# Late norm-sum matmuls in two stages, and the w_up restaging moved from stage B2 to stage B1

### Which function is being tuned?

```
h = rms_norm(x, pre_mix_g);  z = h @ w_in              # 1024 -> 2048
zb, zc, zx, zu = split(z, 512)
y_conv = zb * dwconv3(zc * zx, conv_w)
y_ssm  = s5_mixer(zu, ...)                             # forward and backward scan, gelu, y * sigmoid(y @ w_glu + b_glu)
y = concat(rms_norm(y_conv, gn_conv), rms_norm(y_ssm, gn_ssm)) @ w_out
x = x + rms_norm(y, post_mix_g)
h = rms_norm(x, pre_ffn_g)
up = dwconv3(h @ w_up, ffn_conv_w) + ffn_conv_b        # 1024 -> 5632
x = x + rms_norm((silu(up[..., :2816]) * up[..., 2816:]) @ w_down, post_ffn_g)
```

### Which lines change?

In A and in B2 the matmuls with a matrix of ones, which sum the squares for a norm, are issued later: in A they wait in a list and come after the fourth matmul group of the next tile, together with the rsqrt, the scaling and the store (c4); in B2 they are a pipeline stage of their own, one tile later, and the scaling comes one more tile later. The buffers of the squares go from 4 to 8, ycA from 1 to 2 and y2 from 2 to 3. The restaging of w_up (load with a cast to bf16, store in another layout) moves from B2's first eight tiles to B1's first eight steps: one buffer instead of two, the load on the GpSimd queue at the start of a step, the four stores on the ScalarE queue at its end.

```diff
@@ phase_A
-        yc = sb("ycA", [128, 4, 512], F32)
-        sq = [sb("sqA%d" % i, [128, 512], BF16) for i in range(4)]
+        ycs = [sb("ycA%d" % i, [128, 4, 512], F32) for i in range(2)]
+        sq = [sb("sqA%d" % i, [128, 512], BF16) for i in range(8)]
...
         def c3(i, f):
-            S.act(sq[f][:], yc[:, f, :], AF.Square, rk=["ycA_%d" % f])
-            S.mm(ps_s[:], c.onesb[:], sq[f][:], start=(f == 0), stop=(f == 3), inc=True)
+            yc = ycs[i % 2]
+            q_ = sq[(i % 2) * 4 + f]
+            S.act(q_[:], yc[:, f, :], AF.Square, rk=["ycA%d_%d" % (i % 2, f)])
+            pe_late.append(lambda: S.mm(ps_s[:], c.onesb[:], q_[:], start=(f == 0), stop=(f == 3), inc=True))
+            if f == 3:
+                pe_late.append(lambda: c4(i))
...
-            it.append(lambda: c4(i))
...
                 if m >= 1:
                     evac(m - 1)
+                if m == 3:
+                    while pe_late:
+                        pe_late.pop(0)()
@@ s5_main
+        wst = sb("wupstB", [128, 2 * DFF], BF16)
...
             def step(t):
                 g, h = t, t - 1
                 gv, hv = g < NIT, h >= 0
+                if t < 8:
+                    S.dma("pool", "wupstB", wst[:], c.w_up[t * 128:(t + 1) * 128, :])
...
                 if hv:
                     S.dma("pool", "ygst", c.yg_d[qh, :, s0h:s0h + Lh], yg[:, 0:Lh], writes=[("yg_d", qh, s0h)])
+                if t < 8:
+                    S.dma_split("act", "wupwrB", c.wup_d[:, :, t, :].rearrange("m p c -> p m c"),
+                                wst[:].rearrange("p (m c) -> p m c", c=128), 1, 4, writes=["wup_d"])
@@ phase_B2
-        y2 = [sb("y2_%d" % i, [128, 4, 512]) for i in range(2)]
-        sq = [sb("sqB%d" % i, [128, 512], BF16) for i in range(4)]
+        y2 = [sb("y2_%d" % i, [128, 4, 512]) for i in range(3)]
+        sq = [sb("sqB%d" % i, [128, 512], BF16) for i in range(8)]
...
-        wst = [sb("wupst%d" % i, [128, 2 * DFF], BF16) for i in range(2)]
...
-            if i < 8:
-                S.dma("pool", "wupst%d" % (i % 2), wst[i % 2][:], c.w_up[i * 128:(i + 1) * 128, :])
...
-            if i < 8:
-                S.dma_split("pool", "wupwr%d" % (i % 2), c.wup_d[:, :, i, :].rearrange("m p c -> p m c"),
-                            wst[i % 2][:].rearrange("p (m c) -> p m c", c=128), 1, 4, writes=["wup_d"])
...
             for m in range(4):
-                S.act(sq[m][:], y2[i % 2][:, m, :], AF.Square, rk=["y2_%d_%d" % (i % 2, m)])
-                S.mm(ps_s[i % 2][:], c.onesb[:], sq[m][:], start=(m == 0), stop=(m == 3), inc=True)
+                S.act(sq[(i % 2) * 4 + m][:], y2[i % 3][:, m, :], AF.Square, rk=["y2_%d_%d" % (i % 3, m)])
             load(i + 3)
+
+        def st1b(i):
+            for m in range(4):
+                S.mm(ps_s[i % 2][:], c.onesb[:], sq[(i % 2) * 4 + m][:], start=(m == 0), stop=(m == 3), inc=True)
...
-        pipeline(NTI, [st0, st1, st2])
+        pipeline(NTI, [st0, st1, st1b, st2])
```

More of the change, by code:

```diff
@@ L391, in c2 @@
             s = i % 2
+            yc = ycs[i % 2]
             S.stt(acc[f][:], pbuf[s][:, f, 0:512], cw[:, f, 0:1], acc[f][:], ALU.mult, ALU.add)
             S.stt(acc[f][:], pbuf[s][:, f, 2:514], cw[:, f, 2:3], acc[f][:], ALU.mult, ALU.add)
-            S.tt("dve", yc[:, f, :], acc[f][:], zbb[s][:, f, :], ALU.mult, wk=["ycA_%d" % f])
+            S.tt("dve", yc[:, f, :], acc[f][:], zbb[s][:, f, :], ALU.mult, wk=["ycA%d_%d" % (i % 2, f)])
         def c3(i, f):
-            S.act(sq[f][:], yc[:, f, :], AF.Square, rk=["ycA_%d" % f])
-            S.mm(ps_s[:], c.onesb[:], sq[f][:], start=(f == 0), stop=(f == 3), inc=True)
+            yc = ycs[i % 2]
+            q_ = sq[(i % 2) * 4 + f]
[3 more added lines that the diff above has]
+                pe_late.append(lambda: c4(i))
         def c4(i):
             t0 = tiles[i][0]
+            yc = ycs[i % 2]
             rsqrt_act(S, rst[:], ps_s[:], 1.0 / DC, var[:], c.epsc[:])
@@ L405, in c4 @@
                 S.stt(yn[:, ff, :], yc[:, ff, :], gnc[:, ff:ff + 1], rst[:], ALU.mult, ALU.mult,
-                      rk=["ycA_%d" % ff, "gnc", "rstA"])
+                      rk=["ycA%d_%d" % (i % 2, ff), "gnc", "rstA"])
             S.dma("pool", "ycnst%d" % (i % 2), c.ycat_d[0:4, :, t0:t0 + 512].rearrange("f p t -> p f t"), yn[:],
@@ L413, in conv_items @@
             fn = {"c1": c1, "c2": c2, "c3": c3}
-            it = [(lambda k=k, f=f: fn[k](i, f)) for (k, f) in order]
-            it.append(lambda: c4(i))
-            return it
+            return [(lambda k=k, f=f: fn[k](i, f)) for (k, f) in order]
+        pe_late = []
         load_x(0)
@@ L807, in step @@
                     S.dma("pool", "ygst", c.yg_d[qh, :, s0h:s0h + Lh], yg[:, 0:Lh], writes=[("yg_d", qh, s0h)])
+                if t < 8:
+                    S.dma_split("act", "wupwrB", c.wup_d[:, :, t, :].rearrange("m p c -> p m c"),
+                                wst[:].rearrange("p (m c) -> p m c", c=128), 1, 4, writes=["wup_d"])
+            assert NIT + 1 >= 8
             for t in range(NIT + 1):
@@ L870, in st1 @@
             for m in range(4):
-                S.tt("dve", y2[i % 2][:, m, :], ygf[i % 3][:, m, :], sg[m][:], ALU.mult, wk=["y2_%d_%d" % (i % 2, m)])
+                S.tt("dve", y2[i % 3][:, m, :], ygf[i % 3][:, m, :], sg[m][:], ALU.mult, wk=["y2_%d_%d" % (i % 3, m)])
             for m in range(4):
-                S.act(sq[m][:], y2[i % 2][:, m, :], AF.Square, rk=["y2_%d_%d" % (i % 2, m)])
-                S.mm(ps_s[i % 2][:], c.onesb[:], sq[m][:], start=(m == 0), stop=(m == 3), inc=True)
+                S.act(sq[(i % 2) * 4 + m][:], y2[i % 3][:, m, :], AF.Square, rk=["y2_%d_%d" % (i % 3, m)])
             load(i + 3)
+        def st1b(i):
+            for m in range(4):
+                S.mm(ps_s[i % 2][:], c.onesb[:], sq[(i % 2) * 4 + m][:], start=(m == 0), stop=(m == 3), inc=True)
         def st2(i):
@@ L880, in st2 @@
             for m in range(4):
-                S.stt(y2n[i % 2][:, m, :], y2[i % 2][:, m, :], gns[:, m:m + 1], rst[i % 2][:], ALU.mult, ALU.mult,
-                      rk=["y2_%d_%d" % (i % 2, m), "gns", _nm(rst[i % 2][:])])
+                S.stt(y2n[i % 2][:, m, :], y2[i % 3][:, m, :], gns[:, m:m + 1], rst[i % 2][:], ALU.mult, ALU.mult,
+                      rk=["y2_%d_%d" % (i % 3, m), "gns", _nm(rst[i % 2][:])])
             S.dma("sp", "y2nst%d" % (i % 2), c.ycat_d[4:8, :, t0:t0 + 512].rearrange("f p t -> p f t"), y2n[i % 2][:],
```

### What did one profiled run look like?

How to read it: one execution, slowest core, us unless ns; L and a number is a source line. 1 busy time by engine, 2 the same in 40 slices (tenths; PEclk the granted TensorE clock), 3 DMA queues, 4 the chain that set the end, 5 groups by cost and what they waited for, 6 DMA issues and landing times.

```text
span 6720.8 us, 93996 instructions; the slowest of 8 cores (6685.9 to 6720.8 us)
## 1 busy us (share of the span) xinstructions
PE 5187.6 (77%) x32448; PEld 2504.8 (37%) x32448; DVE 3966.9 (59%) x5375; ACT 2422.4 (36%) x3295; POOL 1765.6 (26%) x1363
## 2 busy tenths in 40 slices
PE   2778777027575757560887399999999999999999
PEld 1333333014343434220343144444444444444444
DVE  1665655669887879351676256447446545645744
ACT  1555555210000000491787134334333333433433
POOL 0000000125453535201111033333333333323333
PEclk9888888568787878785998699999999999999999
DMA  4112121020101010484998223332332332332322
GB/s 79 69 70 85 63 76 38 9 89 26 48 26 48 26 48 26 115 202 126 312 312 278 60 76 101 96 98 71 104 101 70 102 100 73 101 99 80 97 85 79
DMA packets 300115, 633.44 MB, mean 94 GB/s; under 512 B 69376, under 2 KB 119168, under 8 KB 294528
## 3 DMA queue, kind: packets, MB, share of 16 engines
q1 hardware_dynamic: 227632, 409.20, 20.1%
q0 software_dynamic: 57328, 211.87, 10.1%
q10 hardware_dynamic: 14688, 6.36, 0.5%
HBM read 440.21 MB, written 211.29 MB: 97 GB/s over the span
## 4 chain that ended last, share of the span: by engine, by line
PE 55%; DMA 15%; DVE 10%; issue 8%; ACT 6%; POOL 6%; DVEq 0%; SPq 0%; POOLq 0%; ACTq 0%
PE psF L163 39%; PE psA_z L163 8%; POOL Sbf L117 3%; DMA wup_d<-wupst 3%; PE Yps L163 2%; DMA wdn<-w_down 2%; ACT zus L148 2%; PE Xps L163 2%; DMA xtC<-x 2%; PE psFh L163 1%; DVE ygB L117 1%; DVE accA L130 1%; POOL tmF L117 1%; DMA ycC<-ycat_d 1%; ACT junkC L148 1%
## 5 line engine op out<-in xcount | busy, mean ns | idle before, releaser
L163 PE MATMUL psF<-hTF,wu 128*128 128x512 bf16 x8448 | 1919.0, 379 | 126.9 <-DMA wu<-wup_d 123.6
L163 PEld LDWEIGHTS psF<-hTF,wu 128*128 128x128 bf16 x8448 | 780.8, 97 | 1020.1 <-issue 133.3
L117 POOL TENSOR_TENSOR actT<-sgF,avF 128x1024 bf16<-128x1024 f32 x264 | 623.3, 2361 | 1330.5 <-DVE avF L117 1330.5
L163 PE MATMUL psF<-wdn,actT 128*128 128x512 bf16 x4224 | 930.7, 383 | 28.9 <-POOL actT L117 28.9
L130 DVE SCALAR_TENSOR_TENSOR agF<-psF,fw,agF 128x1023 f32<-128x1023 f32 x528 | 677.3, 1283 | 345.9 <-ACT agF L148 317.2
L163 PE MATMUL psA_z<-hT,w_in_sb 128*128 128x512 bf16 x3072 | 773.7, 411 | 98.1 <-ACT zus L148 96.8
L130 DVE SCALAR_TENSOR_TENSOR avF<-psF,fw,avF 128x1023 f32<-128x1023 f32 x528 | 677.3, 1283 | 206.8 <-ACT avF L148 177.4
L163 PE MATMUL Xps<-zum,WXq 128*128 128x512 bf16 (+1 forms) x2048 | 399.7, 361 | 370.1 <-DVE tmD L117 290.7
L163 PEld LDWEIGHTS psF<-wdn,actT 128*128 128x128 bf16 x4224 | 415.2, 99 | 538.7 <-issue 54.8
L130 DVE SCALAR_TENSOR_TENSOR tmpF<-psF,stF,gpo 128x1024 f32<-128x1024 f32 x96 | 123.2, 1284 | 825.0 <-ACT stF L148 825.0
L148 ACT ACTIVATE avF<-psF,fb,fw 128x1024 f32<-128x1024 f32 x264 | 318.0, 1205 | 654.8 <-PE psF L163 640.9
(11 more groups left out here) (199 smaller groups left out, 6230.4 us busy)
## 6 DMA issues: line engine op xcount, KB each, us to landing
wu<-wup_d SPq DMA_DIRECT2D x528, 256.0 KB, 2.6
xt<-x SPq DMA_DIRECT2D x24, 2048.0 KB, 7.9
xtC<-x SPq DMA_DIRECT2D x24, 2048.0 KB, 24.0
x_d<-x1C POOLq DMA_DIRECT2D x96, 512.0 KB, 9.9
x1F<-x_d SPq DMA_DIRECT2D x96, 512.0 KB, 4.3
y<-yoF POOLq DMA_DIRECT2D x96, 512.0 KB, 5.2
ygf<-yg_d SPq DMA_DIRECT2D x24, 1024.0 KB, 7.6
ycC<-ycat_d SPq DMA_DIRECT2D x24, 1024.0 KB, 21.5
```

The source lines that it names most:

```text
L117: return self.op(eng, lambda e: e.tensor_tensor(out=out, in0=in0, in1=in1, op=op), reads=rk if rk is not None else [_nm(in0), _nm(in1)], w ...
L163: return self.op("pe", lambda e: e.matmul(out, lhsT=lhsT, rhs=rhs, start=start, stop=stop, **kw), reads=rk if rk is not None else [_nm(lhs ...
```

### How fast was the old version?

| | |
|---|---|
| timed runs | 7023.16 and 7358.64 us, median 7190.9 us |
| profiled execution: own time / span | 6722.3 us / 6720.8 us |
| span of the eight cores in it | 6685.9 to 6720.8 us |
| busy: PE, DVE, ACT, POOL | 77%, 59%, 36%, 26% |
| stage A (some 0 to 1150 us), 200 to 400 us: PE, DVE, ACT busy | 155.26, 124.93, 111.19 us of 200 |
| stage B1, main part (some 1430 to 2770 us), 1600 to 2000 us: PE, DVE, ACT, POOL busy | 266.48, 337.57, 32.83, 201.38 us of 400 |
| stage B2 (some 2775 to 3188 us): wup_d stores | 32 pieces of 352 KB, median 3.4 us to landing |
| granted clock of TensorE, whole span | 0.896 |

### What was predicted before the run?

The prediction took ScalarE to bound B2's arithmetic and VectorE to bound B1. B2 -143, A -84 and B1 +32 gave -195 us of 6722, 2.9%; carried over, 7190.9 * 0.971 = 6982 us, range 6510 to 7110.

### What happened to the run time?

New time over old: 0.9792, so faster.

| | before | after |
|---|---|---|
| median of the timed runs | 7185.85 us (6730.23 to 7358.64) | 7081.11 us (6592.69 to 7196.99) |
| ratio, undisturbed runs of both | 1 | 0.9792, 95% interval 0.9737 to 0.9846 |
| profiled execution, span | 6720.8 us | 6611.3 us |
| its eight cores | 6685.9 to 6720.8 us | 6553.2 to 6611.3 us |

The kernel is faster by 2.1%, some 140 us of 6720; that it is more than 2% isn't settled, as the interval goes from 1.5 to 2.6%. In most of the timed runs, of either kernel, one die or both ran at a lower clock for part of the time; the ratio leaves those runs out, the medians don't.

A forecast was written before the change was run, and what follows sets the result against it.

The forecast's parts named there:

- B2's tail: End of B2: chained w_up loads and stores run on from 3045 to 3188 us without computing; removing them saves about 143 us.
- the deferred sums: B2: deferring the sums frees TensorE, which isn't the limit there, so nothing was counted.
- the wait that goes: Stage A: TensorE's wait for the squares, 84.1 us in 950 or 3.8 us per tile, goes away.
- I count 3.5 us on 24 tiles, 84 us: Stage A: gain after some of the wait for squares turns up in the wait for zus evictions; 84 us saved.
- the wait for the last evictions: Stage A: TensorE's zus wait, 4.2 us per tile, shrinks only by the later Ln and Exp; may take some first wait.
- B1: B1: chained stores hold ScalarE about 12 us per step, delaying zum loads; slack hides most; 4 us for 8 steps, +32 us.
- The sum: Whole kernel: -143 - 84 + 32 = -195 us of the profiled 6722, 2.9%.
- The way to the other side: B1 stalls 30 us or more a step, all reaching VectorE, A's waits only move: about 7290 us; chance 0.04 slower by over 2%.

### Why was the prediction right in its sign and too large in its size?

**The main cause.** The kernel is faster because stage B2 no longer ends with 137 us (3050.7 to 3187.0) in which w_up is loaded and stored and nothing computes. B2, from the last matmul of B1 to the first of C1, went from 435.6 to 295.5 us, 140 of a net 131 us. With the move of w_up alone, and the sums left where they were, the kernel took 0.9869 of its time (0.9840 to 0.9897) and B2 287.5 us; with the deferral in A alone it took 0.9948 (0.9908 to 0.9988).

**B2's tail: right, with luck in the size.** Foretold was -143 us, from the last computing at about 3045 us to the end of the stores at 3188 us, with nothing for the deferred sums. On the profiled core B2 fell by 140 us, but that is two misses that cancel. The tail, from the last gate matmul (with wg) to C1's first, fell by 131 us, 164.5 to 33.7: VectorE's last scaling and the stores of B2's own output still stand behind the last matmul, and C1's load went out only at 3058.39 us. The other 12 us are a shorter matmul part (243.0 to 230.7), which was put at nothing, and they come with the traffic that left and not with the deferral: with w_up moved and the sums not deferred the matmul part was 232.4 us. ScalarE stayed the limit at 95 us of 100. By the medians of the eight cores B2 fell by 129 us.

**A: the wait that goes was right, what is left of the gain was not.** The step that failed is "I count 3.5 us on 24 tiles, 84 us". It was 1.7 to 1.9 us per tile, 41 us, and 6 us of it are lost behind the last tile, where the postponed sums and scaling now stand alone. The wait for the squares did go away (88 us over the stage). But the wait for the last evictions was expected to shrink by the Ln and Exp that now come later, with some of the first wait perhaps moving into it; it grew by 84 us, 96.8 to 180.8, so nearly the whole first wait moved. In one tile TensorE was done 7.7 us earlier and ScalarE's last eviction came only 3.3 us earlier. The four evictions take 2.46 us each, the matmul group that each belongs to takes 1.73 us (64 matmuls in a row take 13.98 us, so one starts every 216 ns), and on ScalarE the convolution's copies and squares stand between them. The forecast didn't set these two rates side by side. The profile's mean of 411 ns for a matmul is how long one lasts, and eight times that would be a group of 3.3 us, longer than an eviction, and a wait that can go away. With the spacing, four evictions in 10 us against four groups in 7 us show that it can't: in tiles without a convolution it is 5.2 us, before and after.

The Trainium skill, page TensorE: Matmul & The Clock Gate, section Back-to-back issue gap, gives this spacing as N/2.4 + 2.5 ns, 215.8 ns for 512 columns, and this trace agrees: 8 matmuls take 1.89 us including the 0.38 us of the last, 1.51 us for 7 gaps. The same section says that this is the gap of an isolated matmul and that a stream with weight loads comes down to some 131 ns at 512 columns; this trace doesn't bear that out, as 80 matmuls in a row, each with its weight load, took 17.43 us, 216 ns each.

**Where A's 41 us come from, if the waits are as long as before.** Counted on TensorE, between the first and the last matmul with w_in: it stood 200.7 us before and 202.3 us after, and was busy 827.4 and 788.3 us, 39 us less. Part of that is the slow clock after a stop. In a tile read closely TensorE stopped three times before, 3.3 and 1.25 us for squares and 4.0 us for zus; the 8 matmuls after the first stop took 3.35 us, with a granted clock of 0.55 (nearly all at 1.2 GHz), in place of 1.89 us at 1.00 (2.4 GHz). Now it stops once, for 8.4 us. That the clock drops while TensorE stands and comes back with work is also what that page says in its section What's actually happening; the trace agrees, with a granted clock of 1.00 in the tile's long run of matmuls (654 to 671 us), 0.65 in the 8 us of a stop (631 to 639), and 0.50 right behind it (639.2 to 643.0).

But TensorE's busy time doesn't set the pace, since every tile ends, before and after, with TensorE waiting for ScalarE's last eviction. On ScalarE the stretch from the first convolution operation up to that eviction began 0.3 us earlier and got 3.0 us shorter, 16.5 to 13.6 us: 1.3 us for the Ln and Exp that the forecast named, and 1.3 us for two waits of ScalarE for TensorE, 0.64 us of them for the very 8 matmuls that ran slowly. About 1.4 us are given back in front of it, where the four sums now stand. This is read from one tile; no experiment separates the clock's share.

**B1: right in kind, uneven from step to step.** Foretold was +32 us, 4 us for each of 8 steps, because ScalarE stands 12 us on four chained stores and half of the next step's zum loads stand behind it; a long step was to hide most of that and a short one less. It was +41 (+40 by the medians of the eight cores). The stall was as foretold at the end of seven of the eight steps, 10 to 12 us. At five of these VectorE stood under 1 us for it, and at two, behind steps over a short sequence, 10.1 and 9.6 us. At the eighth, also behind a short sequence, the stores met the yg_d store and the weights for the next quarter and held the queue for 22 us; VectorE stood 23.3 us there, against 7.3 us at the same boundary before. With the stores not waiting for each other, B1 was 1366.8 us against 1384.6 with the whole change and 1343.8 before; with the stores moved to the middle of the step besides, 1359.4. The rest looks like traffic that meets at the boundary: in that last kernel the w_up load took 19.9 us to land and TensorE stood 17.9 us for the weights beside it.

The Trainium skill says in DMA: Bandwidth & Descriptors, section Issuing engines are not separate DMA queues, that transfers from ScalarE, SyncE and GpSimd share the same 16 DMA engines and interleave. The trace agrees as far as it goes: the second load of weights on SyncE's queue landed in 19.5 us while GpSimd's w_up load was under way, and in 9.6 us at the same boundary without it.

**The sum.** Foretold -195 us of 6722, 2.9%; measured 2.1% (1.5 to 2.6). On the profiled core it was -131 us, and A's 84 against 35 net is most of the difference. Carried over to the timed runs the forecast was 6982 us, and the median came out at 7081.11 us, within the range of 6510 to 7110 but near its end. That hit says little, as executions of one and the same kernel lie 600 us apart (6730.23 to 7358.64 us before); the ratio is what tests the sum. The way to the other side was 30 us of stall in every step with all of it reaching VectorE and A's waits only moving. Of the stall, one step in eight came near it, at 22 us of stores and 16 us more for VectorE; and A's waits did move, though A got 41 us shorter all the same.

What stays open: how A's loop over the three engines divides. Shortening the zus evictions by 1.9 us each made the tile 2.5 us shorter and left a wait on VectorE's convolution, and putting the convolution's ScalarE work behind the evictions made it 6 us longer (91 us over the stage); which order would be best, and what the deferral is worth then, wasn't tried.

### What carries over to other kernels?

Taking a wait off an engine pays only up to the next thing that it waits for: before counting a wait as gained, follow the other engine to the operation that frees the buffer, and see how much earlier that one comes. A DMA that waits in a compute engine's queue holds all that stands behind it, so chained stores don't belong in front of the next step's loads; and work moved into an idle stretch should start where no other transfers start. Transfers that trail behind a stage's last computing, in front of a barrier, are the gain that one can count on.

### What wasn't expected of the hardware

- Several short stops of TensorE in a tile (3.3, 1.25 and 4.0 us) left it busy for longer than one stop of 8.4 us, as the clock is low behind stops: 8 matmuls took 3.35 us behind the first, at a granted clock of 0.55, and take 1.89 us at 1.00 without it.
- The issue of two loads of 128 KB on ScalarE's queue took 10.17 us where four stores of 352 KB (in pieces of 256 bytes) had just gone out on it and loads of 1152 KB and a store of 2048 KB were under way; it takes 0.80 us otherwise. The four stores themselves had taken 6.63 us to issue.
- ScalarE's eviction of 128x512 takes 2455 ns where it writes with a stride of 64 elements of bf16, and 579 ns where it writes in order. It reads in order in both. The Trainium skill, page SBUF — State Buffer, section Specifications (TRN2), states that each access to a new 16-byte line of that memory costs extra; that fits, as with the stride every element goes to another line.
